# Top-1-group, top-2-expert choice moved into the router's tile loop, with token ranks at the loop's end

## The chip, the cores and the metric

One core of a Trainium2 chip runs the whole program. The metric is the device time of one execution in microseconds, and the figure given for a kernel is the median of its timed runs.

## The reference, cut to what matters

One layer: a recurrent token mixer (an mLSTM group and a gated linear attention group), then a mixture of experts, each added to the residual, and a last RMSNorm. There are 2048 tokens of width 1024, all float32. The change lies in the routing of the mixture of experts:

```python
p_group = softmax(xt @ wr_g + br_g)                  # 4 groups
g_sel   = argmax(p_group)
e_logits = (xt @ wr_e + br_e)[group g_sel]           # 8 experts of that group
top_v, top_i = lax.top_k(e_logits, 2)
gate   = softmax(top_v) * p_group[g_sel]
expert = g_sel * 8 + top_i                           # 2 assignments per token, 32 experts
order  = argsort(expert)                             # assignments sorted by expert
counts = bincount(expert); padded = counts rounded up to 128
slot   = start of the expert's padded region + rank among its assignments
...
y_slots = silu(xb @ w_gate[e]) * (xb @ w_up[e]) @ w_down[e]     # per block of 128 slots
y       = sum over a token's two slots of gate * y_slot
```

## The kernel before, in words

The program has three phases, each an instruction block in which all engines run their own streams and meet at a barrier at its end: mixer_phase (to about 1150 us), router_phase (to about 1366 us) and experts_phase.

**The router** walks 16 tiles of 128 tokens (`tiles`: a hardware loop of 7 steps with two tiles each, and the last two tiles written out with constant indices). For tile i, TensorE transposes the normalised rows (L1439), computes the second half of the output projection of tile i+1 (`project2`, helper L138 to L140), the 36 logits of tile i (L1448) and the first half of the projection of tile i+2 (`project1`). VectorE makes `low(i+2)` (L1463), adds the projection's two halves to the residual of tile i+1 (L1468, L1470), normalises that tile (L1478), and last copies the logits of tile i out of bank 6 with the bias added (L1494). ScalarE squares and copies; GpSimd makes 1/rms (L1383, L1386). On GpSimd the constants of the experts phase (iotas, a matrix of ones, a triangular one) are made in `constants`, called once, in tile 14. The loads of the router's own weights are on SP's queue at the phase's start; TensorE waits for all four of them before tile 0.

**The experts phase** begins with a routing stage and then runs blocks of 128 slots. In the routing stage, in this order:

- VectorE chooses group and experts for all 16 tiles at once, in operations of 128x64 and 128x512 (`first_max`, three times, L1830 to L1834; L1839 to L1847). The one-hot rows of the two choices are summed into `chosen`.
- VectorE and ScalarE make the two gate weights of each token (`wt`, L1850 to L1855).
- TensorE multiplies `chosen` with ones and a triangle (L1734 to L1738): counts per expert, and the rank of each assignment. VectorE turns counts into padded starts (`cnt_i` to `start`, L1858 to L1863) and into a table of block to expert (`past`, `tab`, L1864, L1865).
- VectorE adds start and rank (`slotv`, L1867), picks each token's slot by its one-hot row, and splits it into block and position (L1870 to L1876).
- For each of the two choices (k = 0, 1), VectorE makes the one-hot rows of the block (`blk_w`, L1881), these times the token's number (`blk_tok`, L1883) and 16 one-hot matrices of the position (`pos_hot`, L1886), and signals `hot_ready` (L1888). TensorE multiplies `pos_hot` with `blk_tok`, 16 products per choice (L1749): this gives the token of every slot.
- VectorE makes six small tables for the other engines' loops (`tables`, L1891 to L1896), then `sid`, the token of every slot as an integer (L1899, L1900), and multiplies `blk_w` with the gate weights (L1903). TensorE multiplies `pos_hot` with that, 32 products (L1755): the weight of every slot. I call this the weight product, and the product of L1749 the token product.
- TensorE then transposes the first block's gathered rows (L1764) and goes on with the blocks: gate and up projections (L1777), transposes, down projection (L1801).

Two queues run beside this. SP issues the loads of the first four experts' weights (12 of 1 MB each) as the phase begins, then one expert at a time as slots come free. GpSimd issues the indirect DMAs: first two priming scatters (L1655), which add to rows that hold no token and bring the semaphores `yb_free` to their first value; each waits until it has landed; they wait for `hot_ready`, as their source is `pos_hot`. Then it waits for `sid_ready` and issues the gathers of the first four blocks (L1642, L1645).

## Time and profile before

| what | value |
|---|---|
| median of 3 runs | 2037.62 us (2037.11 to 2039.9) |
| the profiled execution, its own time | 2034.3 us |
| its span, first to last instruction | 2032.5 us |
| PE / PEld / DVE / ACT / POOL busy | 91% / 72% / 46% / 31% / 14% |
| mean granted TensorE clock | 0.957 of full speed |
| router, first to last instruction | 1150.1 to 1366.3 us |
| routing stage, to the first transposes of the experts phase | 1366.8 to 1419.2 us |
| blocks and the final norm | to 2032.5 us |

An execution's time is some 2 us longer than its span. Busy shares are averages over stages with different limits. In the timelines a row gives the start in us from the span's start, the duration, the engine, the line and operation, output and inputs, how many instructions are merged into the row, and in brackets the engine's idle time before it with what ended it.

### The profile page before, as it was taken

The page shows a single profiled execution, that of the slowest core. Times are in us where ns is not written, and L with a number is a line of the kernel's source. Part 1 is how long each engine was busy: PE and PEld are TensorE (multiplying, and loading weights), DVE is VectorE, ACT ScalarE, POOL GpSimd, SP SyncE. Part 2 cuts the span into 40 slices and gives each one's busy share as a digit, 9 for nine tenths or more (in the row PEclk, how much of TensorE's full clock was granted, in tenths as well). Part 3 has the DMA queues.
Part 4 walks back from the last instruction along what each step waited for, and adds up shares of the span by engine and source line. Part 5 has one row for each costly group of instructions (what it writes and reads, how often), then busy time and mean ns, then how long its engine had stood idle before and what let it go on. Part 6 is the DMA issues. An engine that isn't in the chain of part 4 may idle for free. (4 is left out here: it accounts for less than half of the span.)

```text
span 2032.5 us, 29075 instructions
## 1 busy us (share of the span) xinstructions
PE 1846.5 (91%) x9586; PEld 1471.1 (72%) x9587; DVE 935.1 (46%) x2511; ACT 624.8 (31%) x1112; POOL 276.8 (14%) x412
## 2 busy tenths in 40 slices
PE   5799999999999999999997799985999999999990
PEld 4577777877778777778775688865777777777770
DVE  4645665566665566655566433335112222122224
ACT  5543443334443344433345322210111111111113
POOL 4000000000000000000001300011122222222225
PEclk9799999999999999999997899985999999999995
DMA  8977776677877777766776243438499987887738
GB/s 318 352 252 262 269 269 231 235 255 259 279 242 235 242 267 270 257 223 231 261 257 218 76 165 146 150 134 292 169 369 301 301 266 216 270 269 223 224 85 341
DMA packets 131048, 492.14 MB, mean 242 GB/s; under 512 B 17898, under 2 KB 20020, under 8 KB 118724
## 3 DMA queue, kind: packets, MB, share of 16 engines
q1 hardware_dynamic: 111860, 421.95, 58.0%
q0 software_dynamic: 14400, 52.44, 10.7%
q10 hardware_dynamic: 4752, 17.30, 2.3%
q8 instruction: 19, 0.31, 0.1%
q14 instruction: 17, 0.14, 0.0%
HBM read 416.14 MB, written 75.50 MB: 242 GB/s over the span
## 5 line engine op out<-in xcount | busy, mean ns | idle before, releaser
L725 PE MATMUL bank<-w_in_hi,x_hi 128*128 128x512 f32 x952 | 402.9, 423 | 39.9 <-DVE w_ring L1012 19.2
L729 PE MATMUL bank<-w_in_hi,x_lo 128*128 128x512 f32 x952 | 380.2, 399 | 0.0
L726 PE MATMUL bank<-w_ring,x_hi 128*128 128x512 f32 x952 | 379.8, 399 | 0.0
L1777 PE MATMUL bank<-region 128*128 x1536 | 342.5, 381 | 5.5 <-DVE region L1917 5.5
L1777 PEld LDWEIGHTS bank<-region 128*128 128x128 f32 x1536 | 293.8, 191 | 66.2 <-issue 28.2
L725 PEld LDWEIGHTS bank<-w_in_hi,x_hi 128*128 128x128 f32 x952 | 181.2, 190 | 110.5 <-DMA w_ring<-w_split_dram 43.2
L729 PEld LDWEIGHTS bank<-w_in_hi,x_lo 128*128 128x128 f32 x952 | 181.1, 190 | 43.7
L726 PEld LDWEIGHTS bank<-w_ring,x_hi 128*128 128x128 f32 x952 | 181.8, 191 | 33.3
L1801 PE MATMUL bank<-region,hidT 128*128 x376 | 173.6, 604 | 0.0
L1925 DVE TENSOR_TENSOR hid<-silu_gate,bank 128x256 f32<-128x256 f32 x48 | 20.2, 421 | 313.1 <-ACT silu_gate L1705 313.1
L446 POOL TENSOR_TENSOR rs<-ms,mhalf 128x8 f32<-128x8 f32 x17 | 28.0, 1650 | 753.5 <-DVE ms L1229 753.5
L1801 PEld LDWEIGHTS bank<-region,hidT 128*128 128x128 f32 x376 | 67.5, 189 | 70.7 <-issue 67.5
L1065 DVE SCALAR_TENSOR_TENSOR conv_acc<-conv_in,vec,conv_acc 128x128 f32<-128x128 f32 x408 | 111.6, 346 | 1.1
L1705 ACT ACTIVATE silu_gate<-bank 128x256 f32<-128x256 f32 x48 | 18.5, 385 | 286.8 <-PE bank L1777 286.8
L138 PE MATMUL bank<-w_hi,y_hi 128*128 128x512 f32 x256 | 103.4, 404 | 0.5 <-PEq L149 0.5
L1182 DVE COPY_PREDICATED aT<-lmask,bank 128x128 f32<-128x128 uint8 (+1 forms) x256 | 75.4, 355 | 55.4 <-PE bank L897 51.8
L140 PE MATMUL bank<-w_hi,y_lo 128*128 128x512 f32 x256 | 100.5, 392 | 0.0
L139 PE MATMUL bank<-w_lo,y_hi 128*128 128x512 f32 x256 | 100.2, 391 | 0.0
L1717 ACT ACTIVATE region<-bank,w_slot_of 128x512 f32<-128x512 f32 x47 | 32.3, 688 | 195.5 <-PE bank L1801 195.5
L1940 DVE TENSOR_SCALAR region<-bank,w_slot_of 128x512 f32<-128x512 f32 x47 | 35.3, 751 | 116.1 <-PE bank L1801 116.1
L1676 POOL DMA_INDIRECT h_dram<-region,cur_y x47 | 75.1, 1597 | 40.5 <-POOL cur_y L1672 38.8
L1917 DVE COPY region<-bank 128x512 f32<-128x512 f32 x98 | 63.1, 686 | 13.4 <-PE bank L1764 13.4
(301 smaller groups left out, 2709.9 us busy)
## 6 DMA issues: line engine op xcount, KB each, us to landing
w_ring<-w_split_dram SPq DMA_DIRECT2D x448, 512.0 KB, 4.6
region<-w_gate SPq DMA_DIRECT2D x32, 1024.0 KB, 5.0
region<-w_up SPq DMA_DIRECT2D x32, 1024.0 KB, 7.2
region<-w_down SPq DMA_DIRECT2D x32, 1024.0 KB, 11.8
w_split_dram<-w_ring SPq DMA_DIRECT2D x28, 512.0 KB, 8.1
yT_dram<-conv_tanh ACTq DMA_DIRECT2D x17, 512.0 KB, 5.5
x_in<-x ACTq DMA_DIRECT2D x16, 512.0 KB, 5.8
yT<-yT_dram SPq DMA_DIRECT2D x16, 512.0 KB, 4.2
```

The lines of the kernel that those rows point to most:

```text
L138: nc.tensor.matmul(dst, hi, w_hi[:, k, cols], start=(k == 0), stop=False)
L139: nc.tensor.matmul(dst, hi, w_lo[:, k, cols], start=False, stop=False)
L140: mm = nc.tensor.matmul(dst, lo, w_hi[:, k, cols], start=False, stop=(k == KT - 1))
L725: nc.tensor.matmul(dst, xhi[:, k, :], hi_w(g, pos, i), start=first, stop=False)
L726: mm = nc.tensor.matmul(dst, xhi[:, k, :], lo_w(g, pos, i), start=False, stop=False)
L729: mm = nc.tensor.matmul(dst, xlo[:, k, :], hi_w(g, pos, i), start=False, stop=last)
L1065: e = nc.vector.scalar_tensor_tensor(acc[:, i, :], src, w, acc[:, i, :], ALU.mult, ALU.add)
L1182: e = nc.vector.copy_predicated(dst, mask, src)
L1676: pool.indirect_dma_start(h_rows, bass.IndirectOffsetOnAxis(ap=cur_y[1 - p][:, 0:1], axis=0), yb[1 - p], None, compute_op=ALU.add).then_in ...
L1777: mm = nc.tensor.matmul(bank[2 + p][:, i * D_EXPERT:(i + 1) * D_EXPERT], xT[p][:, k, :], w, start=(k == 0), stop=(k == KT - 1))
L1801: mm = nc.tensor.matmul(bank[5 + half][:, :], hidT[:, i, :], w.rearrange("p o f -> p (o f)"), start=(i == 0), stop=(i == 1))
L1917: e = nc.vector.tensor_copy(xT[q][:, 4 * half:4 * half + 4, :], bank[half][:, :].rearrange("p (a b) -> p a b", a=4))
```

## The change

In the router: after the logits of tile i are copied out, VectorE runs `choose(i)`, 16 operations on 128x4 to 128x32, each waiting for the one before, and keeps a running sum of `chosen` over the tiles in `run`. GpSimd makes the constants that this needs (`choice_constants`) at the phase's start, ahead of its first tile; the others stay in tile 14. After the last tile VectorE signals `run_ready`, TensorE makes counts and ranks in three products, and VectorE waits for them before the phase ends.

In the experts phase: the choice and the rank products are gone. The gate weights, the `tab` table and `tables` move behind the `pos_hot` work of VectorE. The 16 `pos_hot` matrices of the second choice are made on ScalarE (16 times Abs, one Relu). TensorE waits for `tab_ready` before the token product, as before. The priming scatters take `ident` as their source, 512 bytes a row in place of 4 KB, and no longer wait for `hot_ready`. The weight product goes to bank 7 and stands behind the wait for `tables`, still ahead of the first transposes; VectorE copies its result out after block 1's copies.

The diff, cut to these parts (router: GpSimd, TensorE, VectorE; experts phase: GpSimd, ScalarE, TensorE, VectorE):

```diff
+            def choice_constants():
                 link(pool.memset(c["zero_i"][:, :], 0))
...
                 link(pool.tensor_copy(c["ones"][:, :], unit[:, :]))
+                link(pool.tensor_copy(c["run"][:, 0, :], c["zero"][:, :].to_broadcast([P, N_EXPERTS])))
                 link(pool.affine_select(out=unit[:, :], in_=unit[:, :], compare_op=ALU.is_ge, fill=0.0, base=-1,
                                         pattern=[[1, P]], channel_multiplier=-1))
                 link(pool.tensor_copy(c["tri"][:, :], unit[:, :]))
...
+                iotas(("iota_e", [[1, N_EXPERTS]], -N_EXPERTS, 0), ("iota_g", [[1, N_GROUPS]], -N_GROUPS, 0))
+                pool.memset(c["zero_i"][:, :], 0).then_inc(iota_ready, 1)
...
+            choice_constants()
...
             project1(1, 0, 1)
             pe.wait_ge(r_loaded, 64)
+            pe.wait_ge(iota_ready, 1)
             tiles(pe, body)
+            pe.wait_ge(run_ready, 1)
+            nc.tensor.matmul(bank[6][:, 0:N_EXPERTS], c["ones"][:, :], c["run"][:, TILES, :], start=True, stop=True)
+            nc.tensor.matmul(bank[7][:, :], c["tri"][:, :], c["chosen"][:, :, :].rearrange("p i e -> p (i e)"),
+                             start=True, stop=False)
+            nc.tensor.matmul(bank[7][:, :], c["ones"][:, :], c["run"][:, 0:TILES, :].rearrange("p i e -> p (i e)"),
+                             start=False, stop=True).then_inc(rank_done, 1)
...
+            def choose(i, j, p):
...
+                v.wait_ge(lg_free, i + 2)
+                link(RED(mx[0], lg, axis=AX.X, op=ALU.max))
+                link(STT(g_eq[:, :], lg, mx[0], c["iota_g"][:, :], ALU.is_equal, ALU.mult))
+                link(RED(g_idx[:, :], g_eq[:, :], axis=AX.X, op=ALU.min))
+                link(TS(g_pen[:, :], c["iota_g"][:, :], g_idx[:, :], NEG, ALU.not_equal, ALU.mult))
+                link(TT(e_lm[:, :].rearrange("p (g e) -> p g e", g=N_GROUPS), le,
+                        g_pen[:, :].unsqueeze(2).to_broadcast([P, N_GROUPS, PER_GROUP]), ALU.add))
+                for k in range(TOP_K):
+                    link(RED(mx[1 + k], e_lm[:, :], axis=AX.X, op=ALU.max))
+                    link(STT(e_eq[:, :], e_lm[:, :], mx[1 + k], c["iota_e"][:, :], ALU.is_equal, ALU.mult))
+                    link(RED(e_idx[:, :], e_eq[:, :], axis=AX.X, op=ALU.min))
+                    link(TS(oh[k], c["iota_e"][:, :], e_idx[:, :], None, ALU.is_equal))
+                    if k == 0:
+                        link(STT(e_lm[:, :], oh[0], 3 * NEG, e_lm[:, :], ALU.mult, ALU.add))
...
+                link(TT(chosen, oh[0], oh[1], ALU.add))
+                link(TT(behind, before.bitcast(F32), chosen.bitcast(F32), ALU.add))
+                v.sem_clear(arg_seq)
...
                 nc.vector.tensor_tensor(dst, bank[6][:, 0:N_GROUPS + N_EXPERTS], br[:, :], ALU.add).then_inc(lg_free, 1)
...
+                choose(i, j, p)
...
+            v.wait_ge(iota_ready, 1)
             tiles(v, body)
-            v.wait_ge(lg_free, TILES + 1)
+            v.sem_inc(run_ready, 1)
+            v.wait_ge(rank_done, 1)
...
+            spare_parts = t["h"].rearrange("i p (a b) -> (i p a) b", b=P)
+            pool.iota(cur_y[0][:, :], pattern=[[0, 1]], base=SEQ * KT, channel_multiplier=1).then_inc(pool_seq, 1)
             pool.wait_ge(pool_seq, 1)
             pool.sem_clear(pool_seq)
-            pool.wait_ge(hot_ready, 1)
             for p in range(2):
-                pool.indirect_dma_start(h_rows, bass.IndirectOffsetOnAxis(ap=cur_y[0][:, 0:1], axis=0),
-                                        pos_hot[:, 0:KT, :].rearrange("p i q -> p (i q)").bitcast(F32), None,
-                                        compute_op=ALU.add).then_inc(yb_free[p], 16)
+                pool.indirect_dma_start(spare_parts, bass.IndirectOffsetOnAxis(ap=cur_y[0][:, 0:1], axis=0),
+                                        c["ident"][:, :], None, compute_op=ALU.add).then_inc(yb_free[p], 16)
                 pool.wait_ge(yb_free[p], 16)
             pool.wait_ge(sid_ready, 1)
...
         @block.scalar
         def _(act):
+            act.wait_ge(pos_ready, 1)
+            for i in range(NT):
+                d = nc.scalar.activation(distance[:, i, :], c["iota_p"][:, :], ACT.Abs, bias=neg_pos[:, i:i + 1])
+            d.then_inc(near, 1)
+            act.wait_ge(near, 1)
+            nc.scalar.activation(pos_hot[:, NT:, :], distance, ACT.Relu, scale=-1.0, bias=1.0).then_inc(hot_act, 1)
...
             pe.sem_inc(d_ready, 1)
             pe.sem_inc(yb_out, 1)
-            pe.wait_ge(oh_ready, 1)
-            nc.tensor.matmul(bank[1][:, :], ones[:, :], chosen, start=True, stop=True).then_inc(count_ready, 1)
-            nc.tensor.matmul(bank[0][:, :], tri[:, :], chosen, start=True, stop=False)
...
-            mm.then_inc(rank_ready, 1)
             pe.wait_ge(tab_ready, 1)
-            nc.tensor.matmul(bank[6][0:1, 0:NB], tab[:, :], c["ident"][0:NB, 0:NB], start=True,
+            nc.tensor.matmul(bank[5][0:1, 0:NB], tab[:, :], c["ident"][0:NB, 0:NB], start=True,
...
             for i in range(TOP_K * NT):
                 if i % NT == 0:
                     pe.wait_ge(hot_ready, i // NT + 1)
-                mm = nc.tensor.matmul(bank[7][:, 0:NB], pos_hot[:, i, :], blk_tok[:, i, :], start=(i == 0),
+                if i == NT:
+                    pe.wait_ge(hot_act, 1)
+                mm = nc.tensor.matmul(bank[0][:, 0:NB], pos_hot[:, i, :], blk_tok[:, i, :], start=(i == 0),
                                       stop=(i == TOP_K * NT - 1))
             mm.then_inc(sid_out, 1)
-            pe.wait_ge(blk_w_ready, TOP_K)
-            for i in range(TOP_K * NT):
-                mm = nc.tensor.matmul(bank[4][:, 0:NB], pos_hot[:, i, :].bitcast(F32), blk_w[:, i, :], start=(i == 0),
-                                      stop=(i == TOP_K * NT - 1))
-            mm.then_inc(w_of_ready, 1)
             pe.wait_ge(tables, 1)
...
...
+            for i in range(TOP_K * NT):
+                mm = nc.tensor.matmul(bank[7][:, 0:NB], pos_hot[:, i, :].bitcast(F32), blk_w[:, i, :], start=(i == 0),
+                                      stop=(i == TOP_K * NT - 1))
+            mm.then_inc(w_of_ready, 1)
             transpose_x(0, 0, 1)
             gate_up(0, 0)
             transpose_x(1, 1, 1)
...
-            def first_max(one_hot, values, m, work, iota, width):
...
-            first_max(ohg[:, :, :], lg, mx[0], gt, iota_g, G)
-            TT(gt, lg, mx[0][:, :].unsqueeze(2).to_broadcast([P, NT, G]), ALU.subtract).then_inc(exm, 1)
...
-            first_max(oh[0], lm, mx[1], tmp, iota_e, E)
-            link(STT(lm, oh[0], 3 * NEG, lm, ALU.mult, ALU.add))
-            first_max(oh[1], lm, mx[2], tmp, iota_e, E)
-            TT(chosen.rearrange("p (i e) -> p i e", e=E), oh[0], oh[1], ALU.add).then_inc(oh_ready, 1)
...
-            v.wait_ge(exm_done, 1)
-            TT(ex[:, :], mx[2][:, :], mx[1][:, :], ALU.subtract).then_inc(exm, 1)
-            link(RED(mx[0][:, :], gt, axis=AX.X, op=ALU.add))
-            v.wait_ge(exm_done, 2)
...
-            v.wait_ge(count_ready, 1)
-            link(RED(count[:, :], bank[1][:, :].rearrange("p (i e) -> p e i", i=NT), axis=AX.X, op=ALU.add))
-            link(TS(cnt_i[:, :], count[:, :], float(P - 1), None, ALU.add))
...
+            link(TS(cnt_i[:, :], bank[6][:, 0:E], float(P - 1), None, ALU.add))
...
             link(TT(start[:, :], pad_end[:, :], cnt[:, :], ALU.subtract))
-            link(TS(past[:, :], pad_end[0:NB, :], c["tok"][0:NB, 0:1], None, ALU.is_lt))
-            RED(tab[:, :], past[:, :], axis=AX.X, op=ALU.add).then_inc(tab_ready, 1)
-            v.wait_ge(rank_ready, 1)
             link(STT(slotv[:, :, :], start[:, :].unsqueeze(1).to_broadcast([P, NT, E]), float(P),
-                     bank[0][:, :].rearrange("p (i e) -> p i e", i=NT), ALU.mult, ALU.add))
...
             for k in range(TOP_K):
-                link(TT(tmp, oh[k], slotv[:, :, :], ALU.mult))
+                link(TT(tmp, oh[k][:, :, :], slotv[:, :, :], ALU.mult))
...
+                if k == 0:
+                    link(STT(pos_f[:, :], blk_f[0][:, :], -float(P), slot_f[0][:, :], ALU.mult, ALU.add))
+                else:
+                    STT(neg_pos[:, :], blk_f[1][:, :], float(P), slot_f[1][:, :], ALU.mult, ALU.subtract).then_inc(pos_ready, 1)
             for k in range(TOP_K):
...
                 link(TT(blk_w[:, part, :], c["iota_b"][:, :].unsqueeze(1).to_broadcast([P, NT, NB]),
                         blk_f[k][:, :].unsqueeze(2).to_broadcast([P, NT, NB]), ALU.is_equal))
...
-                for i in range(NT):
-                    step(TS(pos_hot[:, k * NT + i, :], c["iota_p"][:, :], pos_f[k][:, i:i + 1], None, ALU.is_equal))
+                if k == 0:
+                    for i in range(NT):
+                        step(TS(pos_hot[:, i, :], c["iota_p"][:, :], pos_f[:, i:i + 1], None, ALU.is_equal))
                 settle()
                 nc.vector.memset(sid[:, NB + 2 * k:NB + 2 * k + 2], 0).then_inc(hot_ready, 1)
+            link(TS(past[:, :], pad_end[0:NB, :], c["tok"][0:NB, 0:1], None, ALU.is_lt))
+            RED(tab[:, :], past[:, :], axis=AX.X, op=ALU.add).then_inc(tab_ready, 1)
+            TT(gt, lg, mx[0][:, :].unsqueeze(2).to_broadcast([P, NT, G]), ALU.subtract).then_inc(exm, 1)
+            v.wait_ge(sid_out, 1)
+            v.wait_ge(hot_ready, 2)
+            link(TS(unused[:, :], bank[0][:, 0:NB], 0.0, c["spare"][:, 0:1], ALU.is_equal, ALU.mult))
+            STT(sid[:, 0:NB], bank[0][:, 0:NB], -1.0, unused[:, :], ALU.add, ALU.add).then_inc(sid_ready, 1)
             v.wait_ge(tab_T, 1)
...
             nc.vector.tensor_copy(nblk_i[:, :], pad_end[0:1, E - 1:E]).then_inc(tables, 1)
-            v.wait_ge(sid_out, 1)
-            v.wait_ge(hot_ready, 2)
-            link(TS(unused[:, :], bank[7][:, 0:NB], 0.0, c["spare"][:, 0:1], ALU.is_equal, ALU.mult))
-            STT(sid[:, 0:NB], bank[7][:, 0:NB], -1.0, unused[:, :], ALU.add, ALU.add).then_inc(sid_ready, 1)
+            v.wait_ge(exm_done, 1)
+            TT(ex[:, :], mx[2][:, :], mx[1][:, :], ALU.subtract).then_inc(exm, 1)
+            link(RED(gsum[:, :], gt, axis=AX.X, op=ALU.add))
+            v.wait_ge(exm_done, 2)
...
+            link(TT(wt[1][:, :], wt[0][:, :], ex[:, :], ALU.mult))
             for k in range(TOP_K):
                 part = slice(k * NT, (k + 1) * NT)
                 TT(blk_w[:, part, :], blk_w[:, part, :], wt[k][:, :].unsqueeze(2).to_broadcast([P, NT, NB]),
                    ALU.mult).then_inc(blk_w_ready, 1)
-            v.wait_ge(w_of_ready, 1)
-            nc.vector.tensor_copy(w_slot_of[:, :], bank[4][:, 0:NB]).then_inc(w_of_out, 1)
             v.wait_ge(tables, 1)
             v.wait_ge(sid_ready, 1)
-            v.wait_ge(w_of_out, 1)
             v.sem_clear(dve_seq)
...
             out_x(1, 1)
+            v.wait_ge(w_of_ready, 1)
+            nc.vector.tensor_copy(w_slot_of[:, :], bank[7][:, 0:NB]).then_inc(w_of_out, 1)
+            v.wait_ge(w_of_out, 1)
             v.wait_ge(dve_seq, 2)
```

## Rows read from the trace of the kernel before

**Rows 1.** Timeline, VectorE, from the experts phase's start to the weight product.

```profile
1366.78 0.22 DVE L1830 TENSOR_REDUCE mx<-logits 128x16 f32<-128x64 f32 x1 [0.52 <-PEq L1280]
...
1377.73 0.17 DVE L1850 TENSOR_TENSOR ex<-mx 128x16 f32<-128x16 f32 x1
...
1378.96 0.69 DVE L1858 TENSOR_REDUCE count<-bank 128x32 f32<-128x512 f32 x1
1379.68 0.18 DVE L1859 TENSOR_SCALAR cnt_i<-count 128x32 int32<-128x32 f32 x1
...
1380.82 0.23 DVE L1864 TENSOR_SCALAR past<-pad_end,tok 64x32 f32<-64x32 f32 x1
...
1382.30 0.69 DVE L1867 SCALAR_TENSOR_TENSOR slotv<-start,bank 128x512 f32<-128x512 f32 x1 [1.03 <-PE bank L1738]
...
1387.46 1.22 DVE L1881 TENSOR_TENSOR blk_w<-iota_b,blk_f 128x1024 f32<-128x1024 f32 x1
...
1393.12 1.22 DVE L1881 TENSOR_TENSOR blk_w<-iota_b,blk_f 128x1024 f32<-128x1024 f32 x1
...
1395.52 3.21 DVE L1886 TENSOR_SCALAR pos_hot<-iota_p,pos_f 128x128 fp32r<-128x128 f32 x16
...
1399.70 0.14 DVE L1896 CAST nblk_i<-pad_end 1x1 int32<-1x1 f32 x1
1402.57 0.28 DVE L1899 TENSOR_SCALAR unused<-bank,spare 128x64 f32<-128x64 f32 x1 [2.73 <-PE bank L1749]
...
1403.03 2.35 DVE L1903 TENSOR_TENSOR blk_w<-blk_w,wt 128x1024 f32<-128x1024 f32 x2
```

**Rows 2.** Timeline, TensorE, the same stretch.

```profile
1378.46 0.63 PE L1736 MATMUL bank<-chosen,tri 128*128 128x512 f32 x1
...
1393.26 3.62 PE L1749 MATMUL bank<-blk_tok,pos_hot 128*128 128x64 f32 x16 [10.80 <-DVE sid L1888]
...
1405.44 13.92 PE L1755 MATMUL bank<-blk_w,pos_hot 128*128 128x64 f32 x64 [2.90 <-DVE blk_w L1903]
1419.15 1.91 PE L1764 MATMUL bank<-ident,xg 128*128 128x128 f32 x8
```

**Rows 3.** Windows: length, busy us (instructions) of PE, PEld, DVE, ACT, POOL, clock, DMA, GB/s.

```profile
1414.00:1417.00 3.00, 3.00 (x16) 3.00 (x16) 0.00 (x0) 0.00 (x0) 1.50 (x4) 0.50 0.77 244
```

**Rows 4.** Timeline, GpSimd, the routing stage: the two priming scatters.

```profile
1393.52 2.50 POOL L1655 DMA_INDIRECT h_dram<-pos_hot,cur_y  x1 [26.62 <-DVE sid L1888]
1403.90 1.75 POOL L1655 DMA_INDIRECT h_dram<-pos_hot,cur_y  x1 [7.89 <-DMA h_dram<-pos_hot,cur_y]
```

**Rows 5.** Timeline, the router's loop, VectorE, one tile.

```profile
1191.43 0.69 DVE L1470 TENSOR_TENSOR h<-h,bank 128x512 f32<-128x512 f32 x1 [5.64 <-PE bank L140]
1194.42 2.29 DVE L1478 SCALAR_TENSOR_TENSOR xn<-h,rs,g 128x1024 f32<-128x1024 f32 x1 [2.30 <-POOL rs L1386]
```

**Rows 6.** Timeline, TensorE, the router: transposes of the first and of a later tile.

```profile
1157.63 1.09 PE L1439 MATMUL bank<-ident,xn 128*128 128x128 f32 x8 [1.67 <-DMA br<-br_e]
...
1198.51 1.03 PE L1439 MATMUL bank<-ident,xn 128*128 128x128 f32 x8
```

**Rows 7.** Timeline, the router's start: GpSimd's first instruction.

```profile
1150.77 0.10 POOL L1352 MEMSET zero<- 128x1 f32 x1 [11.89 <-POOLq L149]
```

**Rows 8.** Timeline, GpSimd, the constants in the router's tile 14.

```profile
1343.92 0.10 POOL L1366 MEMSET zero_i<- 128x1 int32 x1
...
1344.35 2.17 POOL L1368 CAST ones<-unit 128x128 fp32r<-128x128 f32 x1
...
1346.96 0.29 POOL L1371 CAST tri<-unit 128x128 fp32r<-128x128 f32 x1
...
1348.04 0.19 POOL L1378 CAST iota_g<-iota_i 128x4 f32<-128x4 int32 x1
```

**Rows 9.** Timeline, the router's start: VectorE's first normalised tile.

```profile
1153.95 2.19 DVE L1478 SCALAR_TENSOR_TENSOR xn<-h,rs,g 128x1024 f32<-128x1024 f32 x1 [2.48 <-DMA g<-norm_g]
```

**Rows 10.** Timeline, ScalarE, activations of 128x128 with a bias column (mixer).

```profile
739.10 1.71 ACT L648 ACTIVATE em<-em,cols 128x128 f32<-128x128 f32 x4
```

More of the change, by code:

```diff
@@ L1356, in _, with link, iotas @@
             pool.sem_clear(pool_seq)
-            def constants():
-                n = [0]
-                def link(ins):
-                    n[0] += 1
-                    ins.then_inc(pool_seq, 1)
-                    pool.wait_ge(pool_seq, n[0])
+            n = [0]
+            def link(ins):
+                n[0] += 1
+                ins.then_inc(pool_seq, 1)
+                pool.wait_ge(pool_seq, n[0])
+            def iotas(*wanted):
+                for name, pattern, base, partition in wanted:
+                    width = pattern[0][1]
+                    link(pool.iota(iota_i[:, 0:width], pattern=pattern, base=base, channel_multiplier=partition))
+                    link(pool.tensor_copy(c[name][:, :], iota_i[:, 0:width]))
+            def constants():
+                iotas(("iota_b", [[1, NB]], 0, 0), ("iota_p", [[1, P]], 0, 0), ("tok", [[P, TILES]], 1, 1),
+                      ("spare", [[0, 1]], SEQ + 1, 1))
+                pool.sem_clear(pool_seq)
+                n[0] = 0
+            def choice_constants():
                 link(pool.memset(c["zero_i"][:, :], 0))
@@ L1480, in normed, with link @@
                                                ALU.mult, ALU.mult).then_inc(xn_ready, 1)
+            def choose(i, j, p):
+                one = slice(i, i + 1) if isinstance(i, int) else bass.ds(i, 1)
+                lg = logits[:, one, 0:N_GROUPS].rearrange("p o c -> p (o c)")
+                le = logits[:, one, N_GROUPS:].rearrange("p o (g e) -> p (o g) e", g=N_GROUPS)
+                mx = [m[:, one] for m in c["mx"]]
+                oh = [o[:, one, :].rearrange("p o e -> p (o e)") for o in c["oh"]]
+                chosen = c["chosen"][:, one, :].rearrange("p o e -> p (o e)")
+                n = [0]
+                def link(ins):
+                    n[0] += 1
+                    ins.then_inc(arg_seq, 1)
+                    v.wait_ge(arg_seq, n[0])
+                TT, TS, STT, RED = (nc.vector.tensor_tensor, nc.vector.tensor_scalar, nc.vector.scalar_tensor_tensor,
+                                    nc.vector.tensor_reduce)
+                v.wait_ge(lg_free, i + 2)
[12 more added lines that the diff above has]
+                        link(STT(e_lm[:, :], oh[0], 3 * NEG, e_lm[:, :], ALU.mult, ALU.add))
+                before, behind = [c["run"][:, slice(k, k + 1) if isinstance(k, int) else bass.ds(k, 1), :]
+                                  .rearrange("p o e -> p (o e)") for k in (i, i + 1)]
+                link(TT(chosen, oh[0], oh[1], ALU.add))
+                link(TT(behind, before.bitcast(F32), chosen.bitcast(F32), ALU.add))
+                v.sem_clear(arg_seq)
@@ L1529, in experts_phase @@
         work = y_all[:, :, :].rearrange("p a (b i e) -> p (a b) i e", b=2, e=E)
-        oh = [work[:, i] for i in range(2)]
-        lm, tmp = work[:, 2], work[:, 3]
+        oh, mx = c["oh"], c["mx"]
+        tmp = work[:, 3]
         slotv = sb("slotv", [P, NT, E])
-        ohg = sb("ohg", [P, NT, G])
         gt = sb("group_work", [P, NT, G])[:, :, :]
-        mx = [sb(f"mx{i}", [P, NT]) for i in range(3)]
-        idx1 = sb("idx1", [P, NT])
         wt = [sb(f"wt{i}", [P, NT]) for i in range(2)]
-        ex = sb("ex", [P, NT])
+        ex, gsum = sb("ex", [P, NT]), sb("gsum", [P, NT])
         slot_f = [sb(f"slot_f{i}", [P, NT]) for i in range(2)]
         slot_i = [sb(f"slot_i{i}", [P, NT], I32) for i in range(2)]
-        count, cnt = sb("count", [P, E]), sb("cnt", [P, E])
+        cnt = sb("cnt", [P, E])
         cnt_i = sb("cnt_i", [P, E], I32)
@@ L1556, in experts_phase @@
         blk_tok = place(nc, y_start, [("blk_tok", TOP_K * NT * NB, F32R)])["blk_tok"].rearrange("p (i b) -> p i b", b=NB)
-        chosen = place(nc, y_start + 4 * 2 * NT * E, [("chosen", NT * E, F32R)])["chosen"]
-        pos_f = [sb(f"pos_f{i}", [P, NT]) for i in range(2)]
+        pos_f, neg_pos = sb("pos_f", [P, NT]), sb("neg_pos", [P, NT])
+        distance = rest[:, 0:2, :].rearrange("p b (i q) -> p (b i) q", q=P)
         blk_i = [sb(f"blk_i{i}", [P, NT], I32) for i in range(2)]
@@ L1824, in _ @@
                                 nc.vector.tensor_reduce)
[L1825 to L1859 removed]
+            lg = logits[:, :, 0:G]
+            link(TS(cnt_i[:, :], bank[6][:, 0:E], float(P - 1), None, ALU.add))
             link(TS(cnt_i[:, :], cnt_i[:, :], P.bit_length() - 1, None, ALU.arith_shift_right))
@@ L1980, in build @@
         c["tok"], c["spare"] = sb("tok", [P, TILES]), sb("spare", [P, 1])
+        c["oh"] = [sb(f"one_hot{k}", [P, TILES, N_EXPERTS]) for k in range(TOP_K)]
+        c["mx"] = [sb(f"mx{i}", [P, TILES]) for i in range(3)]
+        c["chosen"], c["run"] = sb("chosen", [P, TILES, N_EXPERTS], F32R), sb("run", [P, TILES + 1, N_EXPERTS], F32R)
         router_phase(nc, t, c, logits)
```

45 lines of the change are left out of this document (12 added, 33 removed).

## The prediction, made before the kernel with the change had run

> **What bounds the kernel now.** I read the chain of waits first, then the timelines of each engine around the change. The chain is TensorE in the blocks almost throughout; the exceptions that this change can reach lie between the router's last logits and the first transposes of the experts phase. There the reader is to see one serial chain, with E = 1366.78 as its start. VectorE works from E nearly without a break until 1398.7 and twice more after that [rows 1]; TensorE waits for it, 10.80 us ahead of the first token products and 2.90 ahead of the weight product, and starts the first transposes at 1419.15, directly behind the weight product [rows 2]. So the stage is 1419.15 - 1366.78 = 52.4 us long, and whatever ends that weight product earlier moves all blocks earlier. TensorE is at its lower level there, a granted clock of 0.50 of 2.4 GHz, that is 1.2 GHz, at full busy time [rows 3]. GpSimd's two priming scatters take 10.4 us from the first's issue to the second's, and the second starts when the first has landed [rows 4]; their end, near 1410, is covered by the weight product. In the router's loop TensorE has no gaps: VectorE idles 5.64 us of each tile ahead of the residual's second half, waiting for TensorE [rows 5].
>
> **The change part by part.**
>
> *Choice in the tile loop.* Sixteen chained operations per tile. The nearest rows are the five chained operations on 128x32 from `cnt_i` to `start`: 1379.68 to 1380.82, 1.14 us, 0.228 each [rows 1]. So `choose` is 16 x 0.228 = 3.65 us. In tiles 0 to 14 it lies behind the logits and takes from the 5.64 us of idle time; the normalised tile then also ends (1194.42 + 2.29 = 1196.7) 1.8 us ahead of the transposes that use it at 1198.51 [rows 5, 6]. The cover is thus 5.6 + 1.8 = 7.4 us. The loop adds address arithmetic that no row shows; with as much again as a half of `choose` it would be 5.5, still covered. I take 0. If the cover were gone, each of 14 tiles would be late by the excess. What waits behind `choose` on VectorE, the low part of tile i+3 and the first half of a residual, is used a tile later.
>
> *Tail of the router.* For tile 15 nothing covers: 3.65 us, plus the three rank products. The one wide product shown at this clock took 0.63 us [rows 2]; three are 1.9 at most, and with start and overlap I take 1.5. In all 5.2 us later to the barrier. Bounds: 16 x 0.2 + 1.2 = 4.4 and 16 x 0.3 + 1.9 = 6.7. SP's first weight loads and GpSimd's queue start later by the same 5.2.
>
> *Constants moved to the router's start.* GpSimd starts at 1150.77 [rows 7]. In tile 14 the same nine operations ran from 1343.92 to 1348.23, 4.31 us, of which one cast took 2.17 where its like took 0.29 [rows 8]. Without that excess they take 2.4; the copy into `run` and the last memset add 0.5. Then GpSimd makes 1/rms of tile 0; in a later tile VectorE waits 2.30 us for ScalarE's squares and this together [rows 5], of which I give GpSimd 1.0. So the normalised tile starts at 1151.0 + 2.9 + 1.0 = 1154.9 in place of 1153.95 and, with 2.19 us [rows 9], ends at 1157.1. TensorE waits for the last router load until 1157.63 anyway [rows 6]. Cost 0; with the slow cast 1.9 later, a loss of 1.4. I take 0, as VectorE has only its residual to add at that time. The Trainium skill (SBUF — State Buffer, Who interferes with whom) says that a VectorE instruction with two SBUF inputs blocks a GpSimd instruction that reads SBUF until it ends. By it the slow cast was held by the normalisation beside it, and the residual, whose second input is PSUM, would not hold the moved one: the sum by the rule is 0, by the slow row 1.4.
>
> *The routing stage, counted from its new start.* Removed: the choice, 1366.78 to 1377.73, 10.95 us; the sum of counts, 0.72; and the wait for the ranks with `past` and `tab` in it, 1380.82 to 1382.30, 1.48 [rows 1]. Left on VectorE in order: `cnt_i` to `start` 1.14; `slotv` to the positions 5.16 (1382.30 to 1387.46); first `blk_w`, `blk_tok` and 16 `pos_hot` 5.66 (to 1393.12); second `blk_w` and `blk_tok` 2.48 (to 1395.52 and a settling time); `past` and `tab` 2 x 0.23. That is 14.9 us. The other 16 `pos_hot`, 3.21 us, go to ScalarE: 1.71 us per four when chained [rows 10], so at most 6.9 for 16, plus a Relu on 2048 columns, about 2 us by width; from 6.3 on, they end at 15.2.
>
> Here the change gives something back. TensorE waits for `tab_ready` ahead of the token products, and `tab` now comes after both halves of VectorE's one-hot work. So the first half, which ran beside VectorE at 1393.26 before, no longer does: both run in a row, 0.3 + 2 x 3.62 = 7.5 [rows 2], from 15.0 to 22.5. ScalarE's half is wanted at 18.9 and is there with 3.7 us in hand. Then VectorE: `sid` 0.46 (1402.57 to 1403.03); `tables` 1.1 (1398.7 to 1399.84), formerly beside the token product; the gate weights 1.23 (1377.73 to 1378.96), formerly earlier; the two products of `blk_w` 2.35 [rows 1]. That is 5.2, to 27.7. The weight product, 13.7 from its start to the transposes' start [rows 2], ends at 41.4. The move of its code past the wait for `tables` costs nothing, as `blk_w` comes later than `tables`; the copy of its result waits behind block 1's copies and is first used after block 0's down projection.
>
> So 52.4 - 41.4 = 11.0 us are saved. Bounds: 1 us less if ScalarE or semaphores are slower than their rows, 1 more if `tables` and the gate weights overlap better.
>
> *Priming scatters.* On GpSimd's queue they now stand at the stage's start instead of behind `hot_ready`. Two at the old 10.4 each end at 20.8, ahead of `sid`, at 23.0. With an eighth of the bytes they should be no slower. The first gather waits behind them and behind `sid`; in the same loaded DMA queues it would take 10.4 at most and land by 34, seven before it is wanted. The move itself gives no time, but keeps the gathers under the shortened stage.
>
> *Sum.* 5.2 - 11.0 = -5.8 us. The profiled execution took 2034.3 for a span of 2032.5; it becomes 2028.5. The median, 2037.62, stands 3.3 above that execution, so 2031.8. About 0.2%, 4.1 us, is what a measurement of this kernel can tell from no change: faster means below 2033.5, slower above 2041.7.
>
> **The rivals.**
>
> *A dearer tail and start.* The upper bounds hold together: 6.7 for the tail, 1.4 at the start, 10.0 saved. Then 2037.6 - 1.9 = 2035.7, no change. For it: no operation on 128x4 chained through a column is in these rows. Against: five rows' mean stands for sixteen.
>
> *Gathers late.* The scatters and then the gathers queue behind 12 MB of weight loads, which now run at the same time. Were each scatter 17 us, the first gather would land at 34 + 2 + 10 = 46 + some, and the saving shrinks by 5: 2037, no change. Against: the first scatter of before ran in full queues and needed 10.4 with eight times the bytes.
>
> *The loop becomes VectorE-bound: slower.* `choose` in the loop costs more than its cover of 7.4 us, by address arithmetic or slow chained steps. Each us over it costs 14. It decides from 7.4 + 5.8/14 = 7.8 us, 0.49 per operation; at 8.2 us the result is 2037.6 - 5.8 + 11.2 = 2043.0. Against: 0.228 per operation, half of that.
>
> *The clock rises in the stage.* With the token products in one run of 7.2 us, TensorE may reach 2.4 GHz. Eight transposes show the factor: 1.03 at 1198.51, 1.91 at 1419.15 [rows 2, 6]. The weight product would take 6.9 less: 2024.9. Against: a weight product of 14 us left the granted clock at 0.50 to its end [rows 3]. The Trainium skill (TensorE: Matmul & The Clock Gate, What's actually happening) says that the low level is the default and sustained activity lifts it; the trace does not bear that out for products this narrow.
>
> *The change does not do what it says:* none of the parts can be without effect, but a choice that stayed on the chain in each tile is the third rival.
>
> **How the numbers follow.** Forecast 0.61; dearer tail and start 0.14; late gathers 0.10; VectorE-bound loop 0.10; clock 0.05. Faster: forecast 0.59 and clock 0.05, 0.64. Slower: the loop case and a bad end of late gathers, 0.10. Same: the rest, 0.26. The range runs from 2028.0 (tail 4.4 and 1 us more saved give 2030.0, the rest is the spread of the runs) to 2037.5, past the dear tail; the clock case and most of the loop case are outside, some 0.17.
>
> **What would show it.** In the changed profile: the first transposes of the experts phase about 41 us behind VectorE's first operation there; about 5.7 us between the end of the last logits' copy and that operation; TensorE's 32 token products in one run, behind `tab`; tiles of the router as far apart as before; TensorE's first transposes of the router within 0.5 us of 1157.6. The prediction is wrong if the tiles grow, if the gathers end last ahead of the first transposes, or if the clock in the weight product is not 0.50.

## The result, and the profile after

The kernel with the change takes 2031.22 us, the median of 10 runs (2027.14 to 2035.91), against 2037.36 for the kernel before on the same chips (10 runs, 2033.9 to 2039.9). The ratio is 0.9972 with a 95% interval of 0.9961 to 0.9983, that is 3.5 to 7.9 us less. The forecast was 5.8 us less.

The profiled execution hides this: its own time is 2033.79 us, its span 2032.0, only 0.5 less than the span shown of before. The reason lies ahead of the change. In this execution the router's first instruction comes at 1154.05, in the one of before at 1150.1: the mixer, whose code is the same, took 4 us longer. In ten profiles, of both kernels and the eight variants below, the router begins between 1149.15 and 1156.17, in no order that follows the edits. So I compare stages from a start of their own: the router from its first instruction, and the routing stage from E, the start of VectorE's first operation in the experts phase. "E + 41.33" is 41.33 us after that start.

The router's start, in the timelines of GpSimd, VectorE and TensorE of the changed kernel:

```profile
1155.43 0.30 POOL L1384 CAST ones<-unit 128x128 fp32r<-128x128 f32 x1
...
1157.77 0.10 POOL L1390 MEMSET zero_i<- 128x1 int32 x1
```

```profile
1159.06 2.10 DVE L1500 SCALAR_TENSOR_TENSOR xn<-h,rs,g 128x1024 f32<-128x1024 f32 x1 [3.62 <-POOL rs L1401]
```

```profile
1161.33 1.09 PE L1454 MATMUL bank<-ident,xn 128*128 128x128 f32 x8 [1.39 <-DVE xn L1500]
...
1175.03 1.04 PE L1454 MATMUL bank<-ident,xn 128*128 128x128 f32 x8
1188.68 1.04 PE L1454 MATMUL bank<-ident,xn 128*128 128x128 f32 x8
1202.33 1.03 PE L1454 MATMUL bank<-ident,xn 128*128 128x128 f32 x8
```

The constants took 1155.00 to 1157.87, 2.9 us as forecast, with the cast of `ones` at 0.30 in place of 2.17 [rows 8]. TensorE's first transposes now wait for VectorE and no longer for a load, but at 7.28 us after the router's first instruction they are no later than before (1157.63 less 1150.09, 7.54). After that the transposes are 13.65 us apart, in place of 13.61. Four of the variants below, which run the same choice in each tile, have 13.61 as well, so the 0.04 is not the choice's.

A tile of the loop on VectorE, and then two rows of a tile of the kernel before, its residual's two halves:

```profile
1186.78 0.20 DVE L1553 TENSOR_TENSOR logits<-bank,br 128x36 f32 x1
1187.12 0.16 DVE L1522 TENSOR_REDUCE mx<-logits  x1
...
1191.38 0.19 DVE L1538 TENSOR_TENSOR run<-run,chosen  x1
...
1192.23 1.23 DVE L1485 TENSOR_TENSOR y_lo<-yT,y_hi 128x1024 fp32r<-128x1024 f32 x1 [0.66 <-DVE run L1538]
1193.38 0.68 DVE L1490 TENSOR_TENSOR h<-h,bank 128x512 f32<-128x512 f32 x1
...
1195.25 0.69 DVE L1492 TENSOR_TENSOR h<-h,bank 128x512 f32<-128x512 f32 x1 [1.20 <-PE bank L140]
```

```profile
1185.10 0.69 DVE L1468 TENSOR_TENSOR h<-h,bank 128x512 f32<-128x512 f32 x1 [0.76 <-PE bank L140]
1191.43 0.69 DVE L1470 TENSOR_TENSOR h<-h,bank 128x512 f32<-128x512 f32 x1 [5.64 <-PE bank L140]
```

The choice fills 1186.98 to 1192.23, 5.25 us with the loop's own work between its operations; in the tile before it takes 4.84. The idle time ahead of the residual's second half has shrunk from 5.64 [rows 5] to 1.20 (1.60 in the tile before), and still TensorE ends it. The 0.76 us ahead of the first half is gone.

The routing stage, on VectorE and on TensorE:

```profile
1369.86 0.20 DVE L1553 TENSOR_TENSOR logits<-bank,br 128x36 f32<-128x36 f32 x1 [1.94 <-PE bank L1463]
1370.09 0.16 DVE L1522 TENSOR_REDUCE mx<-logits 128x1 f32<-128x4 f32 x1
...
1373.69 0.19 DVE L1538 TENSOR_TENSOR run<-run,chosen 128x32 fp32r<-128x32 f32 x1
1376.00 0.19 DVE L1884 TENSOR_SCALAR cnt_i<-bank 128x32 int32<-128x32 f32 x1 [2.12 <-PEq L1280]
...
1382.31 1.22 DVE L1904 TENSOR_TENSOR blk_w<-iota_b,blk_f 128x1024 f32<-128x1024 f32 x1
...
1390.88 0.18 DVE L1915 TENSOR_REDUCE tab<-past 64x1 f32<-64x32 f32 x1
1390.98 0.21 DVE L1916 TENSOR_TENSOR group_work<-logits,mx 128x64 f32<-128x64 f32 x1
1398.49 0.28 DVE L1919 TENSOR_SCALAR unused<-bank,spare 128x64 f32<-128x64 f32 x1 [7.30 <-PE bank L1806]
```

```profile
1391.11 0.37 PE L1798 MATMUL bank<-ident,tab 64*1 64x64 f32 x2 [15.65 <-DVE tab L1915]
1391.41 7.03 PE L1806 MATMUL bank<-blk_tok,pos_hot 128*128 128x64 f32 x32
1403.66 13.88 PE L1835 MATMUL bank<-blk_w,pos_hot 128*128 128x64 f32 x64 [5.21 <-DVE blk_w L1937]
1417.33 1.91 PE L1816 MATMUL bank<-ident,xg 128*128 128x128 f32 x8
```

E is 1376.00. The token products are one run behind `tab`, and VectorE idles 7.30 us until they end; the first transposes come at E + 41.33, in place of 52.37 [rows 1, 2]. The tail of the router, from the end of the last logits' copy (1370.06) to E, is 5.94 us in place of 0.52.

ScalarE and GpSimd in the same stage:

```profile
1382.43 4.78 ACT L1756 ACTIVATE region<-iota_p,neg_pos 128x128 f32<-128x128 f32 x16 [16.29 <-DVE neg_pos L1900]
1387.24 1.91 ACT L1759 ACTIVATE pos_hot<-region 128x2048 fp32r<-128x2048 f32 x1
```

```profile
1377.09 1.80 POOL L1714 DMA_INDIRECT h_dram<-ident,cur_y  x1 [0.98 <-POOL cur_y L1709]
1386.73 1.54 POOL L1714 DMA_INDIRECT h_dram<-ident,cur_y  x1 [7.83 <-DMA h_dram<-ident,cur_y]
...
1400.27 1.02 POOL L1704 DMA_INDIRECT xg<-xn_dram,cur  x1 [0.90 <-POOL cur L1701]
```

ScalarE is done at E + 13.15. The two scatters are issued 9.64 us apart, with an eighth of the bytes of those that were 10.38 apart [rows 4].

### The profile page after: what moved, and what is told of

It is laid out like the page before. It is cut to its first block and busy times, and to the rows that moved or that the text cites. A ratio compares the mean times of both kernels' runs of the same rounds, so it can differ in the third digit from the quotient of the medians.

```text
span 2032.0 us, 29417 instructions
## 1 busy us (share of the span) xinstructions
PE 1847.1 (91%) x9572; PEld 1467.9 (72%) x9573; DVE 973.3 (48%) x2731; ACT 631.6 (31%) x1129; POOL 277.0 (14%) x414
## 5 line engine op out<-in xcount | busy, mean ns | idle before, releaser
L1948 DVE COPY region<-bank 128x512 f32<-128x512 f32 x98 | 63.1, 686 | 27.7 <-PE bank L1816 27.7
```

The costliest lines, as they stand in the source:

```text
L1948: e = nc.vector.tensor_copy(xT[q][:, 4 * half:4 * half + 4, :], bank[half][:, :].rearrange("p (a b) -> p a b", a=4))
```

## The experiments

Each is the changed kernel with one edit, unless it says otherwise. My theory is the serial chain of the forecast: what VectorE and TensorE do one after the other sets the first transposes, and everything else lies under it.

**Tab behind the token products.**

```diff
-            pe.wait_ge(tab_ready, 1)
-            nc.tensor.matmul(bank[5][0:1, 0:NB], tab[:, :], c["ident"][0:NB, 0:NB], start=True,
-                             stop=True).then_inc(tab_T, 1)
             for i in range(TOP_K * NT):
...
             mm.then_inc(sid_out, 1)
+            pe.wait_ge(tab_ready, 1)
+            nc.tensor.matmul(bank[5][0:1, 0:NB], tab[:, :], c["ident"][0:NB, 0:NB], start=True,
+                             stop=True).then_inc(tab_T, 1)
             pe.wait_ge(tables, 1)
```

> TensorE makes the tab transposition behind the 32 token products instead of ahead of them. If the wait for tab holds the token products back, as forecast, their first half runs again beside VectorE's second one-hot half, from about 12.2 us after VectorE's first operation of the phase, and the last product ends near 19.2 in place of 22.4; the first transposes then come at 38.2 in place of 41.3, and the time falls by about 3 us. Rival, ScalarE's half of pos_hot is what is late: the first half moves forward, but the second waits past 15.7 and less than 3 us is gained. Rival, the stage is bound by the gathers and not by the products: the first transposes stay at 41.

Token products from E + 12.13, first transposes at E + 38.05, 3.3 us earlier; 2028.42 us, ratio to the kernel before 0.9955 (0.9941 to 0.9969). The products ran in one stretch of 7.04 us, so ScalarE's half was not late: the wait for `tab` held them, as forecast. The interval overlaps that of the changed kernel, so it is the stage that shows the gain, and not the time alone.

**Scatters back behind the one-hot work.**

```diff
+            pool.wait_ge(hot_ready, 1)
             for p in range(2):
-                pool.indirect_dma_start(spare_parts, bass.IndirectOffsetOnAxis(ap=cur_y[0][:, 0:1], axis=0),
-                                        c["ident"][:, :], None, compute_op=ALU.add).then_inc(yb_free[p], 16)
+                pool.indirect_dma_start(h_rows, bass.IndirectOffsetOnAxis(ap=cur_y[0][:, 0:1], axis=0),
+                                        pos_hot[:, 0:KT, :].rearrange("p i q -> p (i q)").bitcast(F32), None,
+                                        compute_op=ALU.add).then_inc(yb_free[p], 16)
```

> The two priming scatters stand behind hot_ready again, with pos_hot as source and 4 KB a row, the rest is the changed kernel. Forecast: the move gives little or no time by itself. The first scatter is issued at 12.2 us after VectorE's first operation, the second near 22, the gathers start near 31 to 33 in place of 23.2, and the first lands 9 later, at 41 to 44: the first transposes come 0 to 2.5 us later than 41.3. Rival, the early scatters carry a good part of the gain: the transposes come 5 us later or more. Rival, the gathers were never near the path: transposes at 41.3 and the whole time the same.

TensorE of this variant:

```profile
1399.00 13.88 PE L1837 MATMUL bank<-blk_w,pos_hot 128*128 128x64 f32 x64 [5.21 <-DVE blk_w L1939]
1413.07 1.97 PE L1818 MATMUL bank<-ident,xg 128*128 128x128 f32 x8 [0.19 <-DMA xg<-xn_dram,cur]
```

Its E is 1371.38, so the transposes come at E + 41.69, 0.36 us later, and what ends their wait is now the first gather. The time is 2032.54 us (ratio 0.9978, 0.9965 to 0.9991), not to be told from the changed kernel's. In this order the two scatters were 11.95 us apart and the first gather was issued at E + 35.8. With the gather landing only at E + 41.7, a stage that is shortened further would wait for it; no run here combines this order with a shorter stage.

**Early scatters alone,** in the kernel before:

```diff
-            pool.wait_ge(hot_ready, 1)
...
-                pool.indirect_dma_start(h_rows, bass.IndirectOffsetOnAxis(ap=cur_y[0][:, 0:1], axis=0),
-                                        pos_hot[:, 0:KT, :].rearrange("p i q -> p (i q)").bitcast(F32), None,
-                                        compute_op=ALU.add).then_inc(yb_free[p], 16)
+                pool.indirect_dma_start(spare_parts, bass.IndirectOffsetOnAxis(ap=cur_y[0][:, 0:1], axis=0),
+                                        c["ident"][:, :], None, compute_op=ALU.add).then_inc(yb_free[p], 16)
```

> The kernel before with the early, small priming scatters alone. Forecast: nothing, as the first transposes stood behind the weight product: the first gather is issued 7 us earlier, near 37.5 after VectorE's first operation in place of 44.3, and the first transposes stay at 52.4. Rival, the scatters were what the gathers and the transposes waited for: transposes 3 us or more earlier. Rival, scatters in full queues hold up the weight loads or the routing: transposes later than 52.8.

First gather at E + 38.23 in place of 44.33, first transposes at E + 52.18; 2037.10 us, ratio 0.9993 (0.9983 to 1.0002). The move by itself gives nothing that these times tell, in either kernel.

**The second half of `pos_hot` back on VectorE.**

```diff
-            act.wait_ge(pos_ready, 1)
...
-            nc.scalar.activation(pos_hot[:, NT:, :], distance, ACT.Relu, scale=-1.0, bias=1.0).then_inc(hot_act, 1)
...
-                if i == NT:
-                    pe.wait_ge(hot_act, 1)
...
-                if k == 0:
-                    for i in range(NT):
-                        step(TS(pos_hot[:, i, :], c["iota_p"][:, :], pos_f[:, i:i + 1], None, ALU.is_equal))
+                for i in range(NT):
+                    step(TS(pos_hot[:, k * NT + i, :], c["iota_p"][:, :], (pos_f, neg_pos)[k][:, i:i + 1], None,
+                            ALU.is_equal))
```

> VectorE makes the second half of pos_hot again, as before the change; the rest is the changed kernel. Forecast: ScalarE's share is worth the 3.2 to 3.4 us that 16 of these operations take on VectorE, as tab and with it the token products come that much later: token products at 18.7 in place of 15.4 after VectorE's first operation, first transposes at 44.6 in place of 41.3. Rival, VectorE had that time to spare beside the token products: transposes at 41.3.

Token products at E + 18.65, first transposes at E + 44.57. ScalarE's share is worth 3.24 us. (One run, 2034.73 us.)

**The choice twice in each tile of the loop.**

```diff
                 choose(i, j, p)
+                if not isinstance(i, int):
+                    choose(i, j, p, True)
```

> In the 14 tiles of the hardware loop the 16 operations of the choice run twice, with the same result. They take 5.0 to 5.4 us a tile in the loop; what idle time is left on VectorE is 1.2 to 1.6 us ahead of the residual's second half, and the normalised tile is 1.8 us early. If the choice is hidden only under that cover, the second one exceeds it by about 2 us a tile: tiles of 15.5 in place of 13.65 us, and 25 to 30 us in all. Rival, it is not hidden at all but paid tile by tile: 70 us. Rival, there is more cover than counted, because a late tile is caught up later: no change in the tiles' distance.

(`True` leaves out the wait for the logits, which the first choice has already done.)

The router's transposes, three rows of the waits of 1160 to 1400 (the engine's total wait, times, the longest), and two normalised tiles in a row on VectorE:

```profile
1162.14 1.09 PE L1454 MATMUL bank<-ident,xn 128*128 128x128 f32 x8 [1.57 <-DMA br<-br_e]
...
1381.91 1.09 PE L1454 MATMUL bank<-ident,xn 128*128 128x128 f32 x8
```

```profile
PE bank L138 <- DVE y_lo L1485: 13.8, 11, 2.2
...
PE bank L1454 <- DVE xn L1500: 6.4, 1, 6.4
...
DVE h L1492 <- PE bank L140: 2.5, 1, 2.5
```

```profile
1187.67 2.21 DVE L1500 SCALAR_TENSOR_TENSOR xn<-h,rs,g 128x1024 f32<-128x1024 f32 x1 [2.30 <-POOL rs L1401]
...
1203.89 2.21 DVE L1500 SCALAR_TENSOR_TENSOR xn<-h,rs,g 128x1024 f32<-128x1024 f32 x1 [2.32 <-POOL rs L1401]
```

Fourteen tiles in 219.8 us: 15.7 each in place of 13.65, and the router, to E, 254.4 us in place of 221.95 (one run, 2066.5 us). That is 32.4 us more, where 25 to 30 were expected. So the second choice was paid beyond a cover, and only beyond it, which refutes both rivals. But the cover is not the one I named. VectorE waited for TensorE once, in the loop's first tile (2.5 us); in the changed kernel it does so 15 times, 23.5 us in all. Behind that first tile its normalised tiles come 15.7 to 16.2 us apart, 16.0 on average: VectorE's own chain now sets the pace of the loop. TensorE follows it. Its products waited for `y_lo`, the low part of the next tile but one, 11 times, and for the normalised tile once, at the end. It was slower as well: the granted clock was 0.94 from 1162 to 1384, and 1.00 through the changed kernel's loop. Behind the wait of 2.22 us that ends at 1200.44, for one, products of 128x512 that took 0.39 took 0.63 from 1201.5 to 1204.5.

**Gate weights while VectorE waits.** The products of `blk_w` with the gate weights move ahead of VectorE's wait for the token products, and the weight product directly behind them on TensorE:

```diff
+            v.wait_ge(exm_done, 1)
+            TT(ex[:, :], mx[2][:, :], mx[1][:, :], ALU.subtract).then_inc(exm, 1)
...
+                TT(blk_w[:, part, :], blk_w[:, part, :], wt[k][:, :].unsqueeze(2).to_broadcast([P, NT, NB]),
+                   ALU.mult).then_inc(blk_w_ready, 1)
             v.wait_ge(sid_out, 1)
...
             mm.then_inc(sid_out, 1)
+            pe.wait_ge(blk_w_ready, TOP_K)
...
+            mm.then_inc(w_of_ready, 1)
             pe.wait_ge(tables, 1)
```

> VectorE makes the gate weights and the two products of blk_w while it waits for the token products, and TensorE runs the weight product directly behind the token products, ahead of the wait for tables. If the serial chain of the forecast is right, the weight product starts at 22.6 in place of 27.7 after VectorE's first operation and the first transposes come at 36.3 in place of 41.3: 5 us less. The gathers start at 23.2 as before and land by 33. Rival, the gathers then end last: the transposes come at 33 plus what the loaded queues add, anywhere up to 41.

Weight product from E + 22.15, first transposes at E + 35.84, directly behind it and 5.5 us earlier, so the gathers do not end last; 2026.84 us, ratio 0.9952 (0.9938 to 0.9965).

**Both.** The edit is that of the first run and that of the last together.

> Both savings of the two runs before together: the tab transposition behind the token products, and the gate weights and the weight product directly behind them. If they add, the weight product starts near 19.6 after VectorE's first operation of the phase and the first transposes come at 33.2, 8.1 us ahead of the changed kernel's 41.3; the first gather is issued at 21.0 and lands by 30.5 at the pace of the changed kernel, still ahead. In time about 8 us below the changed kernel. Rival, the gathers, issued into queues full of weight loads, now end last: transposes between 33.2 and 38.

```profile
1384.92 7.04 PE L1802 MATMUL bank<-blk_tok,pos_hot 128*128 128x64 f32 x32 [12.78 <-DVE sid L1911]
1391.89 0.37 PE L1807 MATMUL bank<-ident,tab 64*1 64x64 f32 x2
1392.19 13.91 PE L1811 MATMUL bank<-blk_w,pos_hot 128*128 128x64 f32 x64
1405.89 1.92 PE L1820 MATMUL bank<-ident,xg 128*128 128x128 f32 x8
```

E is 1372.68; the transposes are at E + 33.21. The time is 2023.45 us, ratio 0.9932 (0.9919 to 0.9946): this version beats both kernels, as the changed kernel's interval, from 0.9961 on, lies above its own.

**The weight product behind block 1's transposes,** with `tab` behind the token products:

```diff
-            pe.wait_ge(blk_w_ready, TOP_K)
...
-            mm.then_inc(w_of_ready, 1)
             transpose_x(0, 0, 1)
             gate_up(0, 0)
             transpose_x(1, 1, 1)
+            pe.wait_ge(blk_w_ready, TOP_K)
...
+            mm.then_inc(w_of_ready, 1)
```

> The tab transposition behind the token products, and the weight product behind block 1's transposes instead of ahead of block 0's. Theory: the first transposes then wait for the first gather alone and come at 29.5 to 31 after VectorE's first operation; the weight product finds TensorE at its upper clock, takes 7 us in place of 13.7, 3.3 of it in time in which TensorE waited anyway, so block 1's gate and up products start near 52 in place of 59.1 in the changed kernel: 7 us less. Rival, the product of 64 columns does not keep the upper clock, takes 12 to 14 us and leaves the lower clock to block 1: block 1 starts at 56 or later and the saving is 3 us or less.

```profile
1403.81 1.94 PE L1815 MATMUL bank<-ident,xg 128*128 128x128 f32 x8 [10.29 <-DMA xg<-xn_dram,cur]
1407.89 9.54 PE L1828 MATMUL bank<-region 128*128 x32 [2.14 <-DMA region<-w_up]
1417.27 1.04 PE L1815 MATMUL bank<-ident,xg 128*128 128x128 f32 x8
1418.14 7.26 PE L1837 MATMUL bank<-blk_w,pos_hot 128*128 128x64 f32 x64
1425.91 7.17 PE L1828 MATMUL bank<-region 128*128 x32 [0.51 <-issue]
```

E is 1373.96. The first transposes wait 10.29 us for the gather and start at E + 29.85; the same 64 instructions take 7.26 us in place of 13.88, and block 1's gate and up products start at E + 51.95, against 59.13 in the changed kernel and 51.56 in the run "Both". The time is 2023.19 us, ratio 0.9926 (0.9908 to 0.9944). Two ways to the same gain; the two runs do not tell them apart.

## Why the prediction was right, and where it missed

- **The routing stage.** 11.0 us forecast, 52.37 - 41.33 = 11.04 measured. The token products end at E + 22.4 (22.5 forecast), the weight product starts at E + 27.66 (27.7). The choice, the sum of counts and the wait for the ranks are gone from VectorE's rows. Three other terms are shown by a run each: ScalarE's share by its return (3.24), the loss behind `tab` by its removal (3.3), and what lay between the token and the weight product by moving the gate weights and both products out of it (5.5).
- **The tail.** 5.2 forecast, 5.94 - 0.52 = 5.4 measured. The sixteen operations took 3.79 us, 0.24 each in place of 0.228; the rest is 1.6 (1.5 forecast).
- **The loop.** 0 forecast, and from the router's first instruction to the end of the last logits' copy it is 216.0 us in place of 216.2. What failed in this step is the size of the cover, the time in each tile under which the choice can lie: 7.4 us forecast, 6.4 shown. In the changed kernel the choice and the idle time left behind it are 5.25 and 1.20, in the other tile of the loop's step 4.84 and 1.60, 6.4 both times. In the kernel before, VectorE's two idle times in a tile are 0.76 and 5.64, 6.4 again. The forecast left out the 0.76 and added instead the 1.8 by which the normalised tile was early. The run with the second choice shows that such a lead is spent once and not in every tile: VectorE's tiles grew from 13.65 to 16.0, by 2.35, where the two choices together (9.17 and 8.77 us) are 2.4 to 2.8 over 6.4 but only 1.4 to 1.8 over 7.4. The choice itself took 4.8 to 5.2 in the loop and not 3.65, within the 5.5 allowed. So the margin was 1.2 us and not 3.75, and the third rival would have decided from 6.8 us (6.4 + 5.8/14) and not from 7.8. It came out at 0 with less room than the forecast thought.
- **The start.** 0 forecast, and TensorE's first transposes come 0.3 us earlier. The cast of `ones` took 0.30 in its new place. In tile 14 another cast, of 64 columns, now stands first beside a normalisation of 2.28 us, and it took 2.32. The Trainium skill (SBUF — State Buffer, Who interferes with whom) has a VectorE instruction with two SBUF inputs contend with a GpSimd instruction that reads SBUF. The trace agrees: in the kernel before, the same cast of 64 columns took 0.24 beside a residual (1348.45 to 1349.14), whose second input is in PSUM. The moved cast itself does not try this, as VectorE's last residual ended when it began, at 1155.43.
- **The scatters.** No gain by themselves, as forecast. That an eighth of the bytes makes them no slower was right (9.64 us from issue to issue, for 10.38). The queues were not equally full, though: the DMA engines were 0.97 busy beside the moved ones, and 1.01 and then 0.81 beside those of before. The variant that puts them back has 4 KB a row at 1.02, and there it took 11.95. So most of this time was not that of the bytes.
- **What the sum left out.** Block 0's and block 1's gate and up products on TensorE, in the kernel before and in the changed one:

```profile
1423.25 10.13 PE L1777 MATMUL bank<-region 128*128 x32 [2.19 <-DVE region L1917]
...
1437.60 7.17 PE L1777 MATMUL bank<-region 128*128 x32 [3.35 <-DVE region L1917]
```

```profile
1421.48 9.43 PE L1829 MATMUL bank<-region 128*128 x32 [2.23 <-DVE region L1948]
...
1435.13 8.86 PE L1829 MATMUL bank<-region 128*128 x32 [3.35 <-DVE region L1948]
```

Block 0's took 0.7 less and block 1's 1.7 more, so 10.0 of the 11.04 us arrive at block 2. The forecast has no such term. From the router's first instruction to the end it is 877.95 us in place of 882.4, 4.5 less, in one execution each. Block 1's 8.86 stands in four of the ten profiles, those in which block 0 took 8.60 to 9.43; where block 0 took 9.54 to 10.13, block 1 took 7.17 (in one of these six, the last variant, no idle stretch lies between). In the changed kernel the granted clock fell behind an idle stretch of 3.35 us that the kernel before has as well (columns: length; busy us of PE, PEld, DVE, ACT and POOL; clock; DMA share; GB/s):

```profile
1411.00:1417.30 6.30, 6.30 (x31) 6.30 (x31) 0.00 (x0) 0.00 (x0) 0.00 (x0) 0.50 0.62 247
...
1435.00:1438.00 3.00, 2.87 (x10) 2.37 (x11) 0.00 (x0) 0.00 (x0) 0.00 (x0) 0.72 0.02 5
```

What decides whether the clock falls there was not tried, so this cause stays open. By the two traces the change is worth 4.5 us, by the medians 6.1, and the interval of 3.5 to 7.9 holds both. That 5.8 stands so close to 6.1 is therefore in part luck; the stages carry the mechanism.

The rivals: the loop did not become VectorE-bound (1.20 us of idle time left in a tile); the gathers were covered (issued from E + 24.3 on, 8.8 us to landing by the median, the first wanted at 41.3); the clock did not rise in the weight product, which took 13.88 us, at 0.50 in the first of the rows just shown.

## What to carry to other kernels

Where a serial stage stands between two long ones, move the parts of it that need only one tile into the loop before, if the engine that runs them idles there; size the cover from the engine's idle time in each tile, all of it, and from that alone: a lead that a result has over its use is spent once, and does not come back with the next tile (6.4 us of cover here, not 7.4). Then follow each wait of an in-order queue: a small table ahead of a large product cost 3.3 us here, and work placed behind a wait for no reason of data 5.5. Compare such changes by stages with a start of their own, since an untouched phase ahead of them can vary by more than they give.

## What the runs showed of the hardware

TensorE's clock: the weight product is 64 instructions, two to each of its 32 products. They took 13.88 us in the changed kernel, where the clock was at its lower level before them (0.50) and stayed there. They took 7.26 us in the last variant, where they followed block 0's gate and up products, with a granted clock of 1.00 to their end. In windows of that variant (length, busy us and instructions of PE, PEld, DVE, ACT and POOL, clock, DMA share, GB/s):

```profile
1412.00:1416.00 4.00, 4.00 (x19) 3.44 (x18) 0.00 (x0) 0.00 (x0) 0.00 (x0) 0.91 0.50 199
...
1419.00:1422.00 3.00, 3.00 (x30) 3.00 (x29) 1.62 (x3) 0.19 (x1) 0.00 (x0) 1.00 0.00 0
1422.00:1425.00 3.00, 3.00 (x29) 3.00 (x29) 0.00 (x0) 0.00 (x0) 0.00 (x0) 1.00 0.00 0
```

So in these runs the weight product kept the upper level that it found, and did not bring it. The Trainium skill (TensorE: Matmul & The Clock Gate, What's actually happening) has sustained activity lift the clock. For the weight product at the lower level the trace disagrees (0.50 through 13.88 us without a gap). For block 0's products it agrees (0.91 from 1412 to 1416).

An indirect gather of 512 KB landed 5.1 us after its issue in the kernel before (median of the first five), where the weight loads were nearly done, 8.8 in the changed kernel, where it runs beside them, and 11.7 in the run "Both", where it starts earlier still.
